# Layer 0's norm applied behind the latents' product, and its second modulation block moved to GpSimd beside the attention

**Trace summary.** The page is one execution under the profiler, slowest core; times in us unless marked ns, Lnnn a source line. Parts: engine busy times, 40 slices in busy tenths (PEclk is TensorE's granted clock), DMA queues, the critical chain, the costliest instruction groups (busy, mean ns, idle before and its releaser), DMA issues. The chain is left out here.

```text
span 1788.7 us, 22848 instructions
## 1 busy us (share of the span) xinstructions
PE 1732.2 (97%) x8049; PEld 1391.3 (78%) x8049; DVE 979.6 (55%) x1712; ACT 746.1 (42%) x1291; POOL 756.9 (42%) x406
## 2 busy tenths in 40 slices
PE   7999899998999999999999999999999999999997
PEld 7777666577888777788888888887777888888886
DVE  5999765474579688633333326789775721101112
ACT  6434566623375574422222233466465442222321
POOL 3424266635430334555445557440211644444442
PEclk9999999999999999999999999999999999999998
DMA  7234011153332224455555543322310323222311
GB/s 252 81 106 137 17 36 36 38 186 125 108 100 96 80 95 155 140 189 188 200 188 188 188 141 102 111 95 84 105 36 27 104 95 105 89 100 95 100 53 47
DMA packets 56631, 197.62 MB, mean 110 GB/s; under 512 B 6993, under 2 KB 8017, under 8 KB 56530
## 3 DMA queue, kind: packets, MB, share of 16 engines
q1 hardware_dynamic: 55666, 194.15, 31.6%
q10 hardware_dynamic: 864, 2.11, 0.3%
HBM read 194.14 MB, written 2.10 MB: 110 GB/s over the span
## 5 line engine op out<-in xcount | busy, mean ns | idle before, releaser
L561 POOL TENSOR_TENSOR WL<-RAW,WH 128x1024 fp32r<-128x1024 f32 x234 | 591.8, 2535 | 872.6 <-ACT WH L672 525.0
L1989 PE MATMUL bank<-HH,WH 128*128 128x512 f32 x1120 | 439.2, 392 | 10.2 <-POOLq L566 4.3
L1990 PE MATMUL bank<-HL,WH 128*128 128x512 f32 x1120 | 437.6, 391 | 0.0
L1991 PE MATMUL bank<-HH,WL 128*128 128x512 f32 x1120 | 437.4, 390 | 0.0
L672 ACT ACTIVATE WH<-RAW 128x1024 fp32r<-128x1024 f32 x259 | 270.6, 1051 | 240.7 <-PE bank L1991 220.0
L1989 PEld LDWEIGHTS bank<-HH,WH 128*128 128x128 f32 x1120 | 211.3, 189 | 55.8 <-issue 7.4
L1991 PEld LDWEIGHTS bank<-HH,WL 128*128 128x128 f32 x1120 | 211.3, 189 | 44.3
L1990 PEld LDWEIGHTS bank<-HL,WH 128*128 128x128 f32 x1120 | 211.4, 189 | 43.6
L1909 DVE TENSOR_TENSOR HF<-SILU,bank 128x512 f32<-128x512 f32 x43 | 29.6, 688 | 301.5 <-PE bank L1991 300.6
L1989 PE MATMUL bank<-HDH,WH 128*128 128x512 f32 x352 | 137.1, 390 | 0.0
L1991 PE MATMUL bank<-HDH,WL 128*128 128x512 f32 x352 | 137.0, 389 | 0.0
(11 more groups left out here) (377 smaller groups left out, 2924.2 us busy)
## 6 DMA issues: line engine op xcount, KB each, us to landing
RAW<-in_stream SPq DMA_DIRECT2D x363, 512.0 KB, 3.3
out_t<-YA SPq DMA_DIRECT2D x8, 256.0 KB, 2.2
X<-in_xt ACTq DMA_DIRECT2D x3, 512.0 KB, 10.8
RAW<-in_stream SPq DMA_DIRECT2D x2, 256.0 KB, 3.8
X<-in_xt ACTq DMA_DIRECT2D x2, 256.0 KB, 5.7
ACC<-in_pos SPq DMA_DIRECT2D x1, 256.0 KB
gains<-in_gains SPq DMA_DIRECT2D x1, 224.0 KB
CS<-in_cs SPq DMA_DIRECT2D x1, 128.0 KB
```

Source lines behind the costliest of these rows:

```text
L561: nc.gpsimd.tensor_tensor(lo(k)[:], raw(k)[:], hi(k)[:].bitcast(F32), ALU.subtract).then_inc(sem["passed"], mark("passed", *k))
L1989: nc.tensor.matmul(out, A[0], B[0], start=first, stop=False)
L1990: nc.tensor.matmul(out, A[0], B[1], start=False, stop=False)
L1991: return nc.tensor.matmul(out, A[1], B[0], start=False, stop=last)
```

**Old kernel.**

| what | us |
|---|---|
| median of the runs | 1787.49 |
| profiled execution, its own time | 1790.72 |
| its span | 1788.7 |
| PE busy | 1732.2 |
| DVE busy | 979.6 |
| GpSimd busy | 756.9 |
| ACT busy | 746.1 |

**Task.**

```python
mod = (c @ w_ada + b_ada)[:, None, :]
sh_m, sc_m, g_m, sh_f, sc_f, g_f = jnp.split(mod, 6, axis=-1)
h = rms_norm_2(x) * (1 + sc_m) + sh_m
proj = h @ w_in
x_lru, q_down, kv_down, k_rope, gate_a, gate_b = jnp.split(proj, IN_SPLIT_POINTS, axis=-1)
```

**Patch.**

`m0` joins `DEFERRED`, so layer 0's latents are multiplied as layer 1's are. At that time `HH` and `HL` still hold the operand of `o1`, so the scaled parts of `m0` go to `YH` and `YL`, two buffers of the layer that nothing uses yet. Layer 0's `shift_rows` stand at `o1 5` to `o1 7`. The unread matmuls of `m0` go, the four evictions of `kvq` by ACT become four instructions of DVE, and `latent_steps` of layer 0 move in among the convolutions.

The scale has to be there before `o1`'s first tile is done, so block 1 is summed by GpSimd beside the attention too: `ATT_ADA` is now every fourth unit from 8 to 68, 16 slots. Block 0 is turned in step 50 and block 1 in step 84 (`ATT_MOD`). In `o1` 8 slots of `w_ada` are left instead of 16, two behind each of `o1 2` to `o1 5`.

```diff
-        order += [ada.pop(0) for _ in range((0, 0, 4, 4, 4, 4, 0, 0)[n])]
+        order += [ada.pop(0) for _ in range((0, 0, 2, 2, 2, 2, 0, 0)[n])]
...
-ATT_ADA = tuple(range(4, 76, 9))
+ATT_ADA = tuple(range(8, 72, 4))
+ATT_MOD = {0: 50, 1: 84}
...
-    return key[:2] == ("ada", 0) and key[2] // 8 in (0, MLA_CB)
+    return key[:2] == ("ada", 0) and key[2] // 8 in (0, 1, MLA_CB)
...
-DEFERRED = ("m1", "f1")
+DEFERRED = ("m0", "m1", "f1")
...
-    return key[:2] == ("kvq", 1) or key in (("fg", 1, 0), ("fu", 1, 0))
+    return key[0] == "kvq" or key in (("fg", 1, 0), ("fu", 1, 0))
...
-                key = ("att", ATT_ADA[last] + 4)
+                key = ("att", ATT_MOD[cb])
...
+        def plain(tag):
+
+            return (YH, YL) if tag == "m0" else (HH, HL)
...
             for n in range(KD):
                 split_through(("o1", n))
-                act.wait_ge(sem["x_new"], value("x_new", "m0", n))
+                plain_hi("m0", n)
                 square("m0", n, SQT)
...
-                mods(("o1", n)) if n < KD - 1 else None
-            ada_through(("xl", 0, 0))
-            mods(("o1", KD - 1))
+                mods(("o1", n))
+                if n:
+                    plain_lo("m0", n - 1)
+                if n == KD - 1:
+                    plain_lo("m0", n)
+                for i in {5: (0,), 6: (1, 2), 7: (3,)}.get(n, ()):
+                    shift_rows(0, i)
...
-                if L == 0:
-                    latent_squares()
-                    latent_roots()
-                    latent_turns()
-
...
-                    if L and latent_steps[q]:
+                    if latent_steps[q]:
                         latent_steps[q]()
```

More of the change, by code:

```diff
@@ L539, in pass_to @@
                     if in_attention(k):
-                        if k[2] < 8:
+                        if k[2] < len(ATT_ADA):
                             scale_slot(k)
@@ L575, in scale_slot @@
                     pool.wait_ge(sem["head_sq_read"], value("head_sq_read", head_square(3, NT - 1)))
-                c = 2 * KD + i
-                nc.gpsimd.tensor_scalar(raw(k)[:] if i else accumulator(0, 0), raw(k)[:], vec1[:, c:c + 1],
+                c = 2 * KD + i % 8
+                nc.gpsimd.tensor_scalar(raw(k)[:] if i % 8 else accumulator(0, i // 8), raw(k)[:], vec1[:, c:c + 1],
                                         ones[:, 0:1], ALU.mult, ALU.mult).then_inc(
@@ L702, in norm_hi @@
             def norm_hi(tag, tmp, shift):
-                if tag == "m1":
-                    split_through(("kvq", 1, 1))
+                if tag[0] == "m":
+                    split_through(("kvq", int(tag[1]), 1))
                 elif tag == "f1":
@@ L716, in norm_hi @@
                     ins.then_inc(sem["h_hi"], mark("h_hi", tag, k))
-                    if tag == "m1" and k in (0, 4):
-                        split_through(("kvq", 1, 2 if k == 0 else 3))
+                    if tag[0] == "m" and k in (0, 4):
+                        split_through(("kvq", int(tag[1]), 2 if k == 0 else 3))
             nc.scalar.dma_start(vec1[:], a["vec1"]).then_inc(sem["gain_in"], mark("gain_in", by=16))
@@ L948, in _ @@
                 split_through(("kvq", L, 3))
-                if L == 0:
[L950 to L953, removed]
+                evict(SPREAD[:, 0:448], "shift", L)
                 def decays(ns):
@@ L1165, in plain_lo @@
                 dve.wait_ge(sem["u_hi"], value("u_hi", tag, k))
-                V.scalar_tensor_tensor(out=HL[:, k, :], in0=X[:, k, :], scalar=scale_of(tag)[:, k:k + 1],
-                                       in1=HH[:, k, :].bitcast(F32), op0=ALU.mult, op1=ALU.subtract).then_inc(
+                u_hi, u_lo = plain(tag)
+                V.scalar_tensor_tensor(out=u_lo[:, k, :], in0=X[:, k, :], scalar=scale_of(tag)[:, k:k + 1],
+                                       in1=u_hi[:, k, :].bitcast(F32), op0=ALU.mult, op1=ALU.subtract).then_inc(
                     sem["u_lo"], mark("u_lo", tag, k))
@@ L1670, in _ @@
                 norm(f"m{L}", lambda k: NTMP[:, k % 2, :], sc1[:, L, 0, :], mod[:, L, 0:KD])
[L1671 to L1681, removed]
+                dve.wait_ge(sem["read_act"], value("read_act", "shift", L))
+                for t in range(NT):
+                    dve.wait_ge(sem["full"], value("full", "kvq", L, t))
+                    V.scalar_tensor_tensor(out=KVR[:, t, :], in0=bank_of("kvq", L, t)[:, 0:448],
+                                           scalar=stat[:, 1, t:t + 1], in1=SPREAD[:, 0:448],
+                                           op0=ALU.mult, op1=ALU.add).then_inc(
+                        sem["read_dve"], mark("read_dve", "kvq", L, t))
+                dve.wait_ge(sem["read_dve"], value("read_dve", "kvq", L, NT - 1))
                 def latent_squares():
@@ L2047, in x @@
                         pe.wait_ge(sem["u_lo"], value("u_lo", tag, k))
-                    return HH[:, k, :], HL[:, k, :]
+                    u_hi, u_lo = plain(tag)
+                    return u_hi[:, k, :], u_lo[:, k, :]
                 return x
```

5 lines of the change are left out of this document (2 added, 3 removed).

**Outcome.** Run time went down by 0.85%.

| | before | after |
|---|---|---|
| median of the runs, us | 1786.48 (4 runs, 1783.85 to 1789.66) | 1771.61 (4 runs, 1768.64 to 1773.80) |
| profiled execution, its own time, us | 1790.72 | 1773.46 |
| its span, us | 1788.7 | 1771.7 |

The ratio is 0.9915, with a 95% interval of 0.989 to 0.994: the changed kernel is faster by 0.6 to 1.1%. Two more sets of runs of it, each beside its own runs of before, gave 1774.12 and 1773.87 us, ratios 0.9921 and 0.9919. The forecast was 1775.8, in a range of 1766 to 1784; as a difference it was -11.7, and the three sets measured -14.9, -13.8 and -12.6.

What follows compares the result with a forecast made beforehand. The prediction took PE, busy 97% of the span, as the bound. Its terms, -3.1 - 8.7 - 4.5 + 4.6 = -11.7 us, took the median from 1787.5 to 1775.8 us, in a range of 1766 to 1784.

Steps and rivals of the forecast that it cites:

- Part 1: Attention: block 0's wait goes, block 1's turn moves in, GpSimd takes more slots; -3.1 us in all.
- The stall and its clock: Attention: PE's 3.44 us wait at block 0's turn and 1.7 of slow clock after it go, -5.1 us.
- GpSimd's load: Attention: four units and a slot cost GpSimd 6.36 us, against PE's mean of 6.86 and 5.67 in quick stretches.
- The turn of block 1: Its 8 transposes move from `o1` into the attention: +1.0 us there, -1.0 in `o1`.
- new waits, 1.0, near step 76: Attention: PE waits for GpSimd where four subtractions for `o1` come on top; +1.0 us, ends 0 and 5.
- Part 2: `o1`: waits of 4.0 and 2.2 us, 1.5 of low clock and block 1's turn (1.0) go; -8.7 us.
- rival B: `o1` stays bound by its feed, DVE and GpSimd taking turns; waits return elsewhere, 1783.5 us; chance 0.13.
- Part 3: Norm and `kvq` of layer 0: -7.6 us as in layer 1, plus 3.1 of waits; -4.5, ends -7.6 and 0.
- the sum for the last addition to `X`: DVE's work counted from the end of `o1 6`: addition ends at 10.2 us, so PE waits 1.6 for the squares.
- Rival D: PE waits as long inside `kvq` for sums as ahead of it, norm and `kvq` gain 0; 1780 us; chance 0.08.
- Part 4: Layer 0's gates take over layer 1's order, 147.28 against 142.68 us, with its `ga 5` wait; +4.6, ends 1 and 6.
- Rival C: Layer 0 doesn't pay for the gates, as its norm starts from free buffers and DVE is ahead; 1771 us; chance 0.08.

Runs made afterwards that it cites:

- turn_late: Kernel before with block 0 turned in step 84 of the attention instead of step 71, nothing else changed; 1782.31 us, ratio 0.9972.
- best1: turns_last with one `shift_rows` a tile from `o1 4` to `o1 7` and block 0 turned in step 48 instead of 50; 1765.74 us, ratio 0.9882.
- slots_moved: Kernel before with only block 1's slots moved to GpSimd, turns at steps 50 and 84, norm and latents unchanged; 1774.05 and 1775.97 us, 0.9926 and 0.9941.
- turns_last: Changed kernel with both layers' latents scaled and turned behind the last low part of `gb`; 1767.31 and 1768.11 us, 0.9889 and 0.9893.
- shift_late: Changed kernel with all four `shift_rows` of layer 0 behind the last tile of `o1`; 1781.57 us, ratio 0.9970.

**Why the prediction was right, point by point.**

**Part 1, attention, -3.1: right in its main term, the rest only in sum.** It came to -4.0 in two profiled executions and -2.1 in the third, the one with the low clock. The stall and its clock were worth what was counted (5.1; `turn_late` 5.35), though the turn stood four steps behind unit 67 and not three. GpSimd's load was laid out well, 6.22 us for four units and a slot instead of 6.36. The turn of block 1 cost the 1.0 that was counted. The term "new waits, 1.0, near step 76" was wrong in place: GpSimd makes PE wait nowhere near there. The new waits are for ACT: 1.20 at 293.19, eight microseconds behind the turn that moved to step 50 (`best1` shows that it goes with the turn's step), and 0.17 twice.

That they cost nothing in sum is luck, for another wait went that the prediction didn't count. In before, a tiny instruction of DVE stood beside one of GpSimd's slot additions and took 2.13 us, until GpSimd was done (234.10 + 2.35 = 236.45, 234.34 + 2.13 = 236.47); PE waited 1.55 for what hung on it:

```profile
234.10 2.35 POOL L586 TENSOR_TENSOR ACC<-ACC,RAW 128x1024 f32<-128x1024 f32 x1
...
234.34 2.13 DVE L1644 SCALAR_TENSOR_TENSOR CST<-CST,cvalid,gate 128x8 f32<-128x8 f32 x1
...
236.99 0.44 PE L2277 MATMUL bank<-ident,PC 128*128 128x128 f32 x2 [1.55 <-DVE PC L1649]
```

In the changed kernel the slots stand elsewhere, the same instruction takes 0.23 (at 237.75), and the wait is gone; `turn_late`, with the slots where they were, still has both. So the sum that the runs show is -3.44 - 1.7 - 1.55 + 1.20 + 0.33 + 1.0 = -4.2, against the -4.0 measured.

**Part 2, `o1`, -8.7: right.** -9.4. All waits went, rival B's did not come. The 0.7 over the forecast has two sources. I took the low clock from one place, 1.5 us, while `o1`'s own mean, 0.97 over 56.18, was 1.7. And the idle time of a wait counts from the modelled end of the matmul before it: that matmul started at 405.00 and the one behind the wait of 2.23 at 407.63, 2.63 where 0.23 is usual, so the wait cost 2.40 from start to start. The wait of 2.27 cost 0.16 more in the same way (388.74 to 391.40); if the third did too, that is the other 0.5.

**Part 3, norm and `kvq`, -4.5: too cautious by 1.4.** -5.9 or -6.1. The step that failed is the sum for the last addition to `X`. I let both instructions of the second shift slot take 2.28; of the four of the two slots only one was held, so they took 4.86 together where I had 5.9. And I put the end of that addition at 10.2 us behind the end of `o1 6`; it came at 412.71, 8.4 behind the start of the addition that follows `o1 6` (404.33). So PE waited 0.20 for the squares in place of 1.6. At the spreading it waited 1.05 in place of 1.5. The last two shift instructions were held, 1.71 and 2.69, as counted. Rival D, by which PE waits inside `kvq` as long as it did ahead of it, did not come.

**Part 4, gates, +4.6: 1.3 too much.** +3.3; the stretch took 145.9 to 146.1 in five executions. The mechanism and its place were as foretold: 2.68 us at `ga 5`, for DVE's `WL`. But I took layer 1's difference whole, and in it was a low clock of 8.00 us at 0.62, 3.0 us; behind layer 0's wait the clock was 0.80, 1.6 us. 2.7 + 1.6 - 1.0 (before's own wait) = 3.3. Rival C, that layer 0 doesn't pay, fell.

**The balance.** By the prediction's sum parts 3 and 4 cancel, -4.5 + 4.6, and the gain is that of the slots; `slots_moved` shows it, 0.9926 and 0.9941 against 0.9921 and 0.9919. What the sum did not say is that the bill of part 4 is no fixed price of the deferral: it hangs on a place in DVE's program that layer 1 had all along. `turns_last` takes 6 to 7 us off by moving the steps from there, about half of it in layer 1, where the rows of before had shown the wait.

**The range.** It was said to leave out the best ends of the four parts together. It doesn't: -4.1 - 8.7 - 7.6 + 1 = -19.4 gives 1768.1, above the lower end of 1766. It could have been narrower there; the result doesn't depend on it.

**What to carry over.**

Where a layer's row shows a wait that an edit will copy to another layer, first ask whether the wait can be removed in the layer that has it: here that was worth nearly half as much as the change itself. Give a sum that another engine makes a distance to its reader (17 steps instead of 4 took 5 us away), and check the helper's load by its pace beside the bound engine's, per group of units, not by its busy share: GpSimd was busy for 75% of the attention, and 1.4 us more a slot made it the bound. Look too at what the helper's long instructions fall beside: one that fell on an instruction of 0.23 us of DVE cost PE 1.55.

**What the runs showed of the hardware.**

**A low clock behind a wait comes and goes.** The wait at `ga 5` has the same length, 2.66 to 2.69 us, and the same work behind it, in each of 15 places in ten profiled executions. The granted clock of the 8 us behind it was about 0.80 in all five of layer 0; in the ten of layer 1 it was 0.62 once, about 0.80 three times and 1.00 six times. These stretches, columns as in the earlier trace rows, are of the changed kernel's two layers:

```profile
518.80:526.80 8.00, 8.00 (x29) 6.48 (x30) 7.90 (x11) 7.94 (x11) 0.00 (x0) 0.80 0.42 133
1199.63:1207.63 8.00, 8.00 (x35) 6.65 (x36) 7.90 (x11) 7.94 (x11) 0.00 (x0) 1.00 0.37 133
```

And this is before's layer 1:

```profile
1213.83:1221.83 8.00, 8.00 (x23) 6.33 (x24) 7.90 (x11) 7.46 (x10) 0.00 (x0) 0.62 0.42 133
```

It costs 0, 1.6 or 3.0 us, (1 - clock) x 8, for the same wait. With a handful of such waits in a program this is of the size of the 2 to 9 us by which runs of one kernel differ here, and it is the 2.9 us of layer 1 in the result. A term for it should be a mean with ends (here 15.8 / 15 = 1.1, from 0 to 3), not the one value that the profiled execution happened to have.

**DVE instructions with one operand in SBUF are held too.** In `turns_last` DVE scales the latents while GpSimd subtracts. One instruction of 128 columns took 0.28 or 2.42 us, one of 256 took 0.34 or 2.50, and the long ones end where GpSimd's subtractions of 2.4 us end, within 0.2 us (timeline of DVE, then of GpSimd; the third long one, 2.49 at 568.39, lies beside a subtraction of 2.50 at 568.22):

```profile
562.97 2.42 DVE L1708 TENSOR_SCALAR KVR<-KVR,kst 128x128 f32<-128x128 f32 x1
565.31 2.50 DVE L1707 TENSOR_SCALAR KVR<-KVR,kst 128x256 f32<-128x256 f32 x1
567.73 0.28 DVE L1708 TENSOR_SCALAR KVR<-KVR,kst 128x128 f32<-128x128 f32 x1
...
562.87 4.79 POOL L566 TENSOR_TENSOR WL<-RAW,WH 128x1024 fp32r<-128x1024 f32 x2 [58.35 <-DVE WL L1750]
```

The prediction had said, by the Trainium skill, that an instruction with a single SBUF input goes free; of these eight, three did not. Before's own trace had a case as well: the single-input instruction of layer 1's shift took 2.59 us at 1078.74, beside a subtraction of GpSimd from 1078.61 to 1081.08; in layer 0 of `shift_late` the same instruction, at 409.53 and with GpSimd idle, took 0.45. The Trainium skill ("SBUF — State Buffer", section "Who interferes with whom") says it with a condition that the prediction left out, "outside the 2-port perf modes" (in these DVE also takes the pair of ports that it shares with GpSimd), and names `tensor_scalar` among the operations that can enter such a mode and so contend with GpSimd. These rows agree with that.
